# Summing the first sample's values among the key and gate projections of a hybrid decoder step

## What was changed

Sample 0's eight half sums of values stand between the later key and gate projections and the samples' states, and sample 1's first four in the output norm; the heads get fewer of sample 1 to 3. The correction of sample 0's scores (`later_keys(0)`, `scores_argument(0)`, `sample_weights(0)`) moves ahead accordingly. The means of the key norm go through one bank in two halves (`key_mean`, `key_root`) in place of two banks. The transposes of the samples' queries stand in the middle of the second query projection of the linear attention, in front of the gate projection, and their way through memory is issued ahead of weight tile 8. The sync queue's page loads are spread between the weight tiles.

```diff
--- before.py
+++ after.py
@@ -65,9 +65,9 @@
 Z_PARTS = (((0, 0),), ((1, 0), (3, 384)), ((2, 0),))
 Z_AT = {0: 0, 1: 512, 3: 896, 2: 1024}
 Z_COLS = 1280
-FOLD_AT = {2: 1, 5: 2}
-V_IN_HEADS = (((1, 4), (1, 5)), ((1, 6), (1, 7)), ((2, 0), (2, 1), (2, 2)), ((2, 3), (2, 4), (2, 5)), ((2, 6), (2, 7)),
-              ((3, 0), (3, 1), (3, 2)), ((3, 3), (3, 4), (3, 5)), ((3, 6), (3, 7)))
+FOLD_AT = {1: 1, 4: 2}
+V_IN_HEADS = (((1, 7),), ((2, 0), (2, 1), (2, 2)), ((2, 3), (2, 4)), ((2, 5), (2, 6), (2, 7)), ((3, 0), (3, 1)),
+              ((3, 2), (3, 3)), ((3, 4), (3, 5)), ((3, 6), (3, 7)))
 HEAD_KEYS = (5, 5, 5, 5, 5, 5, 4, 4)
 GATE_KEYS = (4, 4, 3, 3, 3, 3, 3, 3)
 V_IN_GATES = {4: (4, 0), 5: (4, 1), 6: (4, 2), 7: (4, 3)}
@@ -538,19 +538,20 @@
 
             stream(3, 8)
             sp.dma_start(chunk_reset, A["consts"][:, N_CONST:N_CONST + SEQ]).then_inc(reset_landed, 16)
-            stream(8, 9)
             sp.wait_ge(qb_taken, 1)
             sp.dma_start(scratch_q, q_rows).then_inc(qb_landed, 16)
             sp.wait_ge(qb_landed, 16)
             sp.dma_start(view("xT")[:, 0:NB * PAGE_ROW], scratch_q.rearrange("b c -> (b c)").partition_broadcast(P)).then_inc(qb_landed, 16)
-            stream(9, 16)
+            stream(8, 16)
             sp.wait_ge(table_landed, 16)
+
+            read_numbers = {}
 
             def early_pages(first, end):
                 for n in range(first, end):
                     if n % RING_V == 0:
-                        pages = page_numbers(mybir.EngineType.SP, n, RING_V)
-                    page, s = pages[n % RING_V], n % RING_V
+                        read_numbers[n // RING_V] = page_numbers(mybir.EngineType.SP, n, RING_V)
+                    page, s = read_numbers[n // RING_V][n % RING_V], n % RING_V
                     sp.wait_ge(v_free, n + 1)
                     sp.dma_start(vring[:, s, :], A["cache_v"][bass.ds(page, 1)].rearrange("a p n -> (a p) n")).then_inc(v_early[s], 16)
 
@@ -561,17 +562,24 @@
             sp.dma_start(A["new_v"][SEQ:T], vab[0:NB, NT, 0:512]).then_inc(out_done, 16)
             sp.wait_ge(sc_ready, 4)
             sp.dma_start(sstate, A["state"]).then_inc(state_landed, 16)
-            stream(21, FRONT_USES)
+            stream(21, 22)
+            early_pages(RING_V, RING_V + HALF_V)
+            stream(22, 23)
+            early_pages(RING_V + HALF_V, 2 * RING_V)
+            stream(23, FRONT_USES)
             sp.wait_ge(states_done, 2)
             sp.dma_start(A["gla_prompt"], states[:, NCH]).then_inc(out_done, 16)
-            early_pages(RING_V, 2 * RING_V)
+            early_pages(2 * RING_V, 3 * RING_V)
+            stream(FRONT_USES, FRONT_USES + 1)
+            early_pages(3 * RING_V, 4 * RING_V)
+            stream(FRONT_USES + 1, FRONT_USES + 2)
+            early_pages(4 * RING_V, 5 * RING_V)
+            stream(FRONT_USES + 2, FRONT_USES + RING_W)
             sp.wait_ge(qk_done, 8)
             sp.dma_start(A["new_kT"].rearrange("(m p) t -> p m t", p=P), qk[:, 4:8]).then_inc(out_done, 16)
-            stream(FRONT_USES, FRONT_USES + RING_W)
-            early_pages(2 * RING_V, 3 * RING_V)
             sp.wait_ge(ss_ready, 1)
             sp.dma_start(A["gla_sample"], sstate).then_inc(out_done, 16)
-            early_pages(3 * RING_V, 6 * RING_V)
+            early_pages(5 * RING_V, 6 * RING_V)
             sp.wait_ge(so_ready, 2)
             sp.dma_start(h1A, A["x_rows"][0:2 * P].rearrange("(t p) c -> p t c", p=P)).then_inc(rows_landed, 16)
             early_pages(6 * RING_V, 4 * PAGES + RING_V)
@@ -816,6 +824,11 @@
                     act.wait_ge(qkmean, 2 * j + half + 1)
                     inverse_root(norm_buffers(j)[1][:, a:b], bank[6 + half][:, 0:HALF], qkstd)
 
+            def key_root(j, half):
+                a, b = HALVES[half]
+                act.wait_ge(qkmean, 2 * j + half + 1)
+                inverse_root(norm_buffers(j)[1][:, a:b], bank[6][:, 0:HALF], qkstd)
+
             def take_tile(i):
                 take(i)
                 take(i + 1)
@@ -828,10 +841,11 @@
                     roots(j - 1)
             take_tile(8)
             roots(3)
-            take_tile(10)
-            take_tile(AB_ITEM)
+            take(10)
             act.wait_ge(qb_ready, 1)
             c.also(A_, q_rows, bank[6][0:NB, :], ACT.Copy, signal=qb_taken)
+            take(11)
+            take_tile(AB_ITEM)
             for i in range(AB_ITEM + 2, VB_ITEM):
                 take(i)
 
@@ -886,30 +900,33 @@
             late(3)
             squares(5)
             take_rows(0)
-            roots(4)
+            key_root(4, 0)
             late(4)
+            key_root(4, 1)
             late(5)
+            sample_weights(0)
             squares(6)
-            roots(5)
+            key_root(5, 0)
             late(6)
+            key_root(5, 1)
+            key_root(6, 0)
             late(7)
             squares(7)
-            roots(6)
+            key_root(6, 1)
             take_rows(1)
+            key_root(7, 0)
+            key_root(7, 1)
             late(8)
-            logs_and_exps()
-            roots(7)
             late(9)
-            late(10)
-            logs_and_exps()
-            sample_weights(0)
-            for n in range(11, 16):
+            for n in range(10, 16):
                 late(n)
             for par in range(2):
                 act.wait_ge(so_ready, par + 1)
                 src = bank[par][:, 0:16].rearrange("p (m b) -> p m b", m=2)
                 dst = ob[:, :, SEQ:T].rearrange("p (m par) b -> p par m b", par=2)[:, par]
                 c.also(A_, dst, src, ACT.Copy, signal=o_taken)
+            take_v(0)
+
             def ob_square(h):
                 c.settle()
                 if h == 3:
@@ -961,7 +978,6 @@
             act.wait_ge(yb_ready, GH)
             act.wait_ge(out_done, 16 * 5)
             head_logits(0)
-            take_v(0)
             head_logs(0)
             head_logits(1)
             sample_logs(1)
@@ -1343,6 +1359,7 @@
             scores_softplus(0)
             keys(1)
             gla_masks(1)
+            scores_argument(0)
             keys(1)
             head_norm(4)
             gla_states(1)
@@ -1354,12 +1371,12 @@
             c.then(V.tensor_tensor, sstate, sstate, dec, ALU.mult)
             head_norm(7)
             sample_state(0)
-            scores_argument(0)
             for b in range(1, NB):
                 keys(1)
                 sample_state(b)
             dve.wait_ge(vb_taken, NB)
             dve.sem_inc(ss_ready, 1)
+            own_heads(0)
             keys(6)
 
             def ob_norm(h):
@@ -1370,8 +1387,6 @@
 
             for h in range(GH):
                 ob_norm(h)
-                if h == GH - 1:
-                    own_heads(0)
                 keys(2)
             keys(1)
             scores_bias(1)
@@ -1718,13 +1733,25 @@
                 for half, (a, b) in enumerate(HALVES):
                     mm(bank[6 + half][:, 0:HALF], cst("mean_head"), sq[:, a:b], start=True, stop=True).then_inc(qkmean, 1)
 
+            def key_mean(j, half):
+                a, b = HALVES[half]
+                pe.wait_ge(qksq, 2 * (j + 1))
+                pe.wait_ge(qkstd, 2 * j + half)
+                mm(bank[6][:, 0:HALF], cst("mean_head"), ob_tmp[:, (j - 4) % 3, a:b], start=True, stop=True).then_inc(qkmean, 1)
+
             for j in range(4):
                 project(S_QA + j)
                 if j >= 1:
                     head_means(j - 1)
             project(S_QB)
             head_means(3)
-            project(S_QB + 1)
+            project_half(S_QB + 1, 0)
+            pe.wait_ge(qk_done, 4)
+            pe.wait_ge(qkstd, 8)
+            for m in range(4):
+                last = tr(bank[6][0:NB, m * P:m * P + P], qk[:, m, SEQ:T], ident)
+            last.then_inc(qb_ready, 1)
+            project_half(S_QB + 1, 1)
             pe.wait_ge(wab_landed, 96)
             for a, b in HALVES:
                 out = item(made_items[0])[:, 0:HALF]
@@ -1733,11 +1760,6 @@
                     rows = slice(32 * (k % 4), 32 * (k % 4) + 32)
                     last = mm(out[rows], abw[:, k], xn[:, k, a:b], start=(k < 4), stop=(k >= 4), skip_group_check=True)
                 last.then_inc(proj_ready, 1)
-            pe.wait_ge(qk_done, 4)
-            pe.wait_ge(qkstd, 8)
-            for m in range(4):
-                last = tr(bank[6][0:NB, m * P:m * P + P], qk[:, m, SEQ:T], ident)
-            last.then_inc(qb_ready, 1)
             for j in range(2, 4):
                 project(S_QB + j)
             pe.wait_ge(proj_taken, AB_ITEM + 2)
@@ -1870,28 +1892,37 @@
             late(2)
             late(3)
             gla_rows(0)
-            head_means(4)
+            pe.wait_ge(qb_taken, 1)
+            key_mean(4, 0)
             late(4)
+            key_mean(4, 1)
             gla_scores(1)
+            pe.wait_ge(qkstd, 10)
+            later_keys(0)
             late(5)
-            head_means(5)
+            pe.wait_ge(dec_arg, 1)
```

(31 more changed lines are left out.)

## What the kernel has to compute

```python
def trunk_layer(h, p, q_off, past_k, past_v, s0, ...):
    xn = rmsnorm(h, norm1_g)
    z = xn @ w_in
    qa, ka, va, qb, kb, vb, rb, ab, gza, gzb = jnp.split(z, _IN_SPLITS, axis=-1)
    qa = rmsnorm(qa.reshape(bsz, t, SB_HEADS, SB_HEAD_DIM), qa_norm_g)
    ka = rmsnorm(ka.reshape(bsz, t, SB_HEADS, SB_HEAD_DIM), ka_norm_g)
    ...
    ya = sb_attend(qa, k_segs, v_segs, q_off, k_pos, sb_bias)   # stick-breaking attention
    ob, s_new = gla_scan(qb, kb, vb, log_a, s0)                 # gated linear attention
    yb = rmsnorm(ob, ob_norm_g).reshape(bsz, t, GLA_VW) * jax.nn.silu(rb)
    h = h + (sigmoid(gza + b_gate[0]) * (ya @ w_up_a) + sigmoid(gzb + b_gate[1]) * (yb @ w_up_b)) @ w_o
    h = h + peer(rmsnorm(h, norm2_g), ...)     # 128 experts a token, gathered from memory
    h = h + (p @ w_ple) * jax.nn.sigmoid(rmsnorm(h, norm3_g) @ w_ple_gate)

def sb_attend(...):      # query t reads keys s < t
    z = einsum(q, k) * scale + bias
    log_keep = where(mask, log_sigmoid(-z), 0.0)
    later = cumsum(log_keep, reverse=True) - log_keep
    w = where(mask, exp(log_sigmoid(z) + later), 0.0)
    return einsum(w, v)
```

## Where the time went without the edit

| what | value |
|---|---|
| time, median of 3 runs | 2111.53 us (2111.21 to 2112.06) |
| profiled execution, its own time | 2113.06 us |
| its span | 2111.3 us |
| TensorE matmul busy | 1614.8 us (76%) |
| VectorE busy | 1367.0 us (65%) |
| ScalarE busy | 659.6 us (31%) |
| GpSimd busy | 793.4 us (38%) |
| DMA | 769.21 MB, mean 364 GB/s |
| chain that ended last | DMA 41%, TensorE 37%, VectorE 9% |

### Profiler output for the unedited kernel

The page is one execution under the profiler, slowest core; times in us unless marked ns, Lnnn a source line. Parts: engine busy times, 40 slices in busy tenths (PEclk is TensorE's granted clock), DMA queues, the critical chain, the costliest instruction groups (busy, mean ns, idle before and its releaser), DMA issues.

```text
span 2111.3 us, 23992 instructions
## 1 busy us (share of the span) xinstructions
PE 1614.8 (76%) x8044; PEld 741.8 (35%) x8044; DVE 1367.0 (65%) x2675; ACT 659.6 (31%) x1838; POOL 793.4 (38%) x881
## 2 busy tenths in 40 slices
PE   8999989999997757767778677667557567466677
PEld 6638534477254313333322133233112112111112
DVE  2598889866046786666554557778567797455553
ACT  3123244320022224444422333323233423223323
POOL 1232233322353444343433444434244454444440
PEclk9999899999998978999889798898578769788889
DMA  4676799998898999999999999999999999999993
GB/s 166 215 269 221 257 372 335 326 329 279 306 342 316 417 404 417 418 417 420 401 378 420 402 420 419 419 410 420 418 388 405 405 410 416 391 413 415 421 421 156
DMA packets 157019, 769.21 MB, mean 364 GB/s; under 512 B 26456, under 2 KB 26936, under 8 KB 89312
## 3 DMA queue, kind: packets, MB, share of 16 engines
q0 software_dynamic: 103072, 637.59, 75.3%
q1 hardware_dynamic: 53824, 130.10, 17.2%
HBM read 759.41 MB, written 5.58 MB: 362 GB/s over the span
## 4 chain that ended last, share of the span: by engine, by line
DMA 41%; PE 37%; DVE 9%; issue 5%; POOL 4%; ACT 3%; SPq 0%; POOLq 0%; DVEq 0%; ACTq 0%
DMA arena<-experts_in,arena 36%; PE bank L2133 9%; PE bank L1704 6%; DVE arena L191 5%; POOL arena L751 4%; DVE arena L1645 4%; DMA arena<-cache_v_in 4%; PE bank L1755 3%; PE bank L1988 3%; PE bank L1786 2%; PE bank L2111 2%; PE bank L2016 2%; PE bank L2045 2%; PE bank L2000 1%; ACT arena L1175 1%
## 5 line engine op out<-in xcount | busy, mean ns | idle before, releaser
L2133 PE MATMUL bank<-arena 64*64 64x512 f32 x4096 | 634.7, 750 | 424.0 <-ACT arena L1175 417.4
L1645 DVE CUSTOM_DVE_ANT_0 arena<-arena 128x1024 f32<-128x1024 f32 x520 | 631.7, 1227 | 481.0 <-DMA arena<-experts_in,arena 471.9
L751 POOL DMA_INDIRECT arena<-experts_in,arena x520 | 602.4, 1159 | 833.7 <-PE bank L2133 708.7
L2133 PEld LDWEIGHTS bank<-arena 64*64 64x64 f32 x4096 | 157.5, 158 | 845.1 <-ACT arena L1175 606.3
L1164 ACT ACTIVATE arena<-arena 128x2 f32<-128x2 f32 x260 | 52.8, 203 | 895.9 <-DVE arena L1645 884.2
L711 POOL DMA_DIRECT2D arena<-cache_k_in x256 | 137.8, 538 | 362.4 <-DVE arena L1240 293.4
L1240 DVE TENSOR_TENSOR arena<-arena 128x1024 f32<-128x1024 f32 x128 | 156.3, 1223 | 29.5 <-DMA arena<-scratch_q 16.5
L1228 DVE TENSOR_REDUCE arena<-arena 128x16 f32<-128x1024 f32 x128 | 155.1, 1214 | 0.0
L1175 ACT ACTIVATE arena<-arena 128x64 f32<-128x64 f32 (+1 forms) x520 | 152.3, 340 | 8.5
L2045 PE MATMUL bank<-arena 128*128 128x256 f32 (+1 forms) x512 | 128.3, 404 | 6.3 <-DVE arena L191 5.6
L191 ACT ACTIVATE arena<-bank,arena 128x512 f32<-128x512 f32 (+4 forms) x144 | 76.6, 560 | 180.3 <-PE bank L1988 79.7
(11 more groups left out here) (98 smaller groups left out, 1384.9 us busy)
## 6 DMA issues: line engine op xcount, KB each, us to landing
arena<-cache_k_in POOLq DMA_DIRECT2D x256, 256.0 KB, 4.9
arena<-w_stream_in SPq DMA_DIRECT2D x120, 512.0 KB
arena<-cache_v_in SPq DMA_DIRECT2D x160, 256.0 KB, 6.2
arena<-cache_v_in POOLq DMA_DIRECT2D x96, 256.0 KB, 5.0
arena<-experts_in,arena POOLq DMA_INDIRECT x520
arena<-xT_in SPq DMA_DIRECT2D x4, 520.0 KB, 5.5
arena<-scratch_q SPq DMA_DIRECT2D x1, 2048.0 KB
arena<-x_rows_in SPq DMA_DIRECT2D x2, 1024.0 KB
```

The lines of the kernel that those rows point to most:

```text
L751: pool.indirect_dma_start(gring[:, s, :], None, A["experts"], bass.IndirectOffsetOnAxis(ap=rows, axis=0)).then_inc(g_landed[s], 16)
L1645: last = V.tensor_tensor_reduce(gring[:, s, 0:D], gring[:, s, 0:D], x_rows, 1.0, 0.0, ALU.mult, ALU.add, dot[:, s:s + 1])
L2133: last = mm(bank[2 * r + c2][out, :], diag[rows, s], gring[rows, s, cols], start=start, stop=True, skip_group_check=True)
```

## On the chip

New time over old: 0.9983, so close to no change.

| | before | after |
|---|---|---|
| time, median of 20 runs each, taken together | 2110.11 us (2104.08 to 2114.14) | 2106.41 us (2102.26 to 2112.12) |
| ratio to before, 95% interval | | 0.9983 (0.9975 to 0.9991) |
| span of the profiled execution | 2111.3 us | 2103.0 us |

The change makes the kernel faster by 3.7 us, 0.17%. The two profiled spans differ by more, 8.3 us, because single executions scatter by 10 us; what the change does is read in the front part, by landmarks of one profiled execution each.

A forecast was written before the change was run, and what follows sets the result against it. The prediction took TensorE to bound 154 to 252 us and after 429 us, and transfers to bound 252 to 429 us. Gains 12 - 4 + 2 = 10 us gave 2101.5 us, range 2092 to 2108.5 us.

The forecast's parts named there:

- What moves, and how many bytes: By about 252 us eight half sums done instead of four: 16 pages of 256 KB, 4.2 MB, leave the saturated stretch.
- the forecast's way to a slower kernel: Early half sums meet late pages between projections, about 7 us for each of two, later waits stay: 2120 us; slower 0.09.
- the transfers set the stretch from 252 to 429 us, so that 12 us of it go: From 252 to 429 us DMA sets the pace, share 0.97; 4.2 MB less at 349 GB/s saves 12 us.
- the waits for pages taken as the ceiling: Up to 430 us, value sums' weight loads waited 40.4 us for cache_v pages: the most that can be won.
- the early sums add 4 us to the stretch without slack: Four half sums at 1.05 us move into 154 to 252 us, where TensorE is full: 4 us lost, net gain 8.
- sooner queries bring 2 us: Queries leave about 5 us sooner, VectorE's key products and page loads move ahead: some 2 us off the saturated stretch.
- the key means in one bank hide behind the projections: Key means in one bank add ScalarE round trips, taken as hidden behind the projections; no cost in the sum.

## Review

### Why the prediction was wrong in size, though its direction held

The change made the kernel 3.7 us faster (ratio 0.9983, 0.9975 to 0.9991), because it lets the first sample's value pages come while the DMA engines have room; the forecast was 10 us. With five of the eight early half sums of values put back behind the samples' states the kernel took 1.0022 of the time before (1.0009 to 1.0035). Of the 9.4 us won from the second head's sums on, 5.1 us had been lost ahead of them: the heads begin later, because VectorE's work between the samples' last state and the first head now sets their start, and the moved sums put that state off.

- **What moves, and how many bytes: right.** The forecast was eight early half sums instead of four by 252 us, 4.2 MB out of the busy stretch. The rate from 154 to 252 us rose from 225 to 272 GB/s, 4.6 MB in 98 us. The early half sums met their pages at 1.05 us each, so the forecast's way to a slower kernel, late pages among the projections, did not occur. (Its price of 2120 us does not follow from its terms: two late sums at 7 us make 14 us, which is about 2126 us.)
- **That the transfers set the stretch from 252 to 429 us, so that 12 us of it go: this step failed.** It was read from a DMA share of 0.97. From the second head's sums to the end of the heads something near it came true: the time fell from 113.2 to 103.8 us, the waits of weight loads for value pages there from 19.4 to 11.6 us. Ahead of the first head it did not. In the kernel before TensorE waited there for pages until 297.3 us, but VectorE finished the first head's logits, the sums' other input, at 295.1 us: the page waits in front of that head were worth at most 2.3 us, however long the list of them was. So the waits for pages taken as the ceiling, 40.4 us up to 430 us, fell by 17.7 us, and the heads end only 4.2 us sooner. After the change VectorE finishes those logits at 300.9 us, and the sums begin then, behind 3.4 us of waiting for VectorE, which is busy for 47.2 of the 48.9 us from 252.0 us on. Seven added multiplications on VectorE, 4.8 us, put between the last state and the first head delayed the head's sums by 5.0 us and the end of the heads by 4.0. Six pairs of key products taken from behind the output norms in this stretch, and put among the states, let the heads begin 5.2 us sooner, and the kernel came to 0.9942 of the time before (0.9928 to 0.9956); with six pairs taken from ahead of the norms instead, where VectorE waits for ScalarE anyway, the heads began no sooner.
- **That the early sums add 4 us to the stretch without slack: right in kind, short in size.** Eight half sums instead of two stand ahead of the last state, 6 x 1.05 us, and with short waits of TensorE that state ends 7.6 us later (253.1 instead of 245.5). The forecast set this cost against a gain in the whole stretch; in fact it comes through to the first head: VectorE's logits are 5.8 us later, the sums 3.6, since 2.3 us of the delay take the place of page waits. Another 1.5 us go in the first head itself, where TensorE's matmuls run at a granted clock of 0.80 instead of 1.00 behind its wait for VectorE (7.8 us instead of 6.3). That makes 5.1 us at the second head's sums.
- **That sooner queries bring 2 us: failed.** VectorE begins its key products 5.1 us sooner (70.7 instead of 75.8) and loses the lead at about 118 us in a wait for ScalarE that was not there before, 4.9 us in the changed kernel and 4.5 us with the queries alone. With the queries alone the kernel before took 0.9997 of its time (0.9985 to 1.0009), and the changed kernel with the queries put back stayed at 0.9982 (0.9968 to 0.9996).
- **That the key means in one bank hide behind the projections: nearly.** The trace shows one wait for ScalarE there, 0.46 us. They were not timed alone, and neither was the new order of the page loads in the sync queue.

The sum as the traces have it, to the end of the heads: -9.4 in heads 1 to 7, +5.1 ahead of them, 0 for the queries, -4.2 us (rounded); the first gather is issued 5.7 us sooner, and the medians differ by 3.7 us, with 1.9 to 5.3 us in the interval. These are landmarks of single executions, and the time of heads 1 to 7 differs by about 4 us between the changed kernel and its variants (100.0 to 104.3 us), so the parts are less sure than the median. What of the 5.1 us is due to the state alone was not isolated: moving five of the sums behind the states brought the state forward by 4.8 us, but then these sums waited for their pages and the first head came 12.5 us later.

The Trainium skill, "Perfetto Trace Analysis", section "Identifying the Most-Contended Engine", calls the engine with the highest occupancy the one to work on first, and takes for the DMA its use of HBM bandwidth instead of its busy share. In the changed kernel's stretch from the last state to the first head the busy shares tie (VectorE 47.2 of 48.9 us, DMA share 0.97), while the DMA moved 357 GB/s, below the 422 GB/s of the fastest slice on the same profile's page. The added and the moved VectorE work decided for VectorE, which agrees with that measure. The same page's section "Optimization Strategy" asks for the gaps on the engine that one wants to improve, and for what ends them; on TensorE this finds the gap of 3.4 us in front of the first head's sums, ended by VectorE.

### What to carry to other kernels

A wait is worth only the distance to the next thing that would have held the same instruction: before pricing it, look up when the other inputs of the instruction behind it were ready. Here 21.0 us of page waits in weight loads around the start of the heads had VectorE's result only 2.3 us ahead of their end. Work that is moved into an idle resource's time can still cost on another engine: where it stands ahead of a result that another engine's long list hangs on, price that delay too (here 7.6 us at the last state and 5.1 us at the second head, against 9.4 us won). And work taken out of that list only counts behind the point where a second chain, here through TensorE and ScalarE, joins it; in the same way an earlier start on VectorE was worth nothing, since it ran into a wait for ScalarE.

### What the runs showed of the hardware

A wait of TensorE cost more than its own length. The first head's two 128x512 matmuls took 1.12 us in the kernel before, where no idle time preceded them, and 2.07 us behind the 3.38 us gap in the changed kernel. Behind a gap of 10.96 us, with the added VectorE work, they took no longer, 2.08 us, and behind one of 2.48 us, with key products moved from behind the norms, 1.41 us. The granted clock was 0.50, the lower of the two levels (1.2 GHz), in the first 2.0 us behind the 3.38 us gap, and 1.00 (2.4 GHz) from 304.7 us on; in the kernel before it was 1.00 throughout the first head. From the first head's sums to the second's it was 0.92 in the changed kernel and 1.00 before, and the stretch was 19.7 us long instead of 18.1.
